# Weights as 16 KB rows in 2 MB units, with modulation and three projections by quarters of D

## The edit

- On the host every weight is laid out so that a 2 MB unit is 128 rows of 16 KB, one row per partition. Before, rows of the units were 8 KB (modulation), 2 KB (projections), 1 KB (compression), and 8 and 4 KB for the experts' first and second weights.
- For the experts a unit is two k-tiles of w1 or four k-tiles of w2, one load of 2 MB in place of two of 1 MB. In memory an expert's w1 has a 64 KB row per partition, w2 one of 32 KB. Semaphores count units.
- The small parameters are packed on the host in three arrays: `columns` (with c), loaded first on SyncE's queue, then x, then the stream; `heads` and `attn_par` are loaded behind the fourth unit.
- The 8 MB of modulation weights come as four units by columns, each with the shift and scale of 256 channels (a quarter of D). Between them come four units with the rows of these 256 channels for the projections kslc, kwin and q0. x is transposed unmodulated, then modulated by quarters, and three projections are accumulated side by side in PSUM, a quarter at a time.

The core of the diff:

```diff
+START_JOBS = [("kslc",), ("kwin",), ("q", 0)]
+NQ = 4
+QK_TILES = KD // NQ
...
-STREAM = [("ada", 0, k) for k in range(4)] + [("kslc",), ("kwin",), ("q", 0), ("q", 1), ("kcmp",), ("lrux", 0)] + [("cmp", k) for k in range(4)]
+STREAM = []
+for _q in range(NQ):
+    STREAM += [("adaq", _q), ("startq", _q)]
+STREAM += [("q", 1), ("kcmp",), ("lrux", 0)] + [("cmp", k) for k in range(4)]
...
+def unit_words(u):
+
+    return {"startq": QK_TILES * len(START_JOBS) * 512, "lrugate": 2048}.get(u[0], 4096)
...
+            sp.dma_start(cols[:, :], columns).then_inc(sem("cols_in"), 16)
+            for t in range(TT):
+                sp.dma_start(xs[:, t, :], x[0, t * P:(t + 1) * P, :]).then_inc(sem(f"x_in{t}"), 16)
...
             for n, u in enumerate(STREAM):
                 if n >= NSLOT:
                     name, value = read_by(STREAM[n - NSLOT])
                     sp.wait_ge(sem(name), value)
...
-                if u[0] == "ada":
-                    sp.dma_start(dst.rearrange("p (k n) -> p k n", k=2), wk(ada_w[0], 2 * u[2], 2, 2048 * u[1], 2048)).then_inc(full, 16)
-                elif u[0] in IN_COL:
-                    sp.dma_start(dst.rearrange("p (k n) -> p k n", k=KD), wk(w_in[0], 0, KD, IN_COL[u[0]] + 512 * u[1], 512)).then_inc(full, 16)
-                elif u[0] in ONE_COL:
-                    sp.dma_start(dst.rearrange("p (k n) -> p k n", k=KD), wk(w_in[0], 0, KD, ONE_COL[u[0]], 512)).then_inc(full, 16)
...
+                words = unit_words(u)
+                sp.dma_start(slot(u)[:, 0:words], stream[n, :, 0:words]).then_inc(sem(f"stream_full{n % NSLOT}"), 16)
+                if u == ("startq", 1):
+                    sp.dma_start(head[:, :], heads).then_inc(sem("head_in"), 16)
+                    sp.dma_start(W1[:, 12224:13248], attn_par).then_inc(sem("attn_par_in"), 16)
...
+            def w1_unit(e, u):
+
+                return (moe_w1[e, :, 2 * u:2 * u + 2, :].rearrange("p k n -> p (k n)") if isinstance(e, int)
+                        else moe_w1[bass.ds(e, 1), :, 2 * u:2 * u + 2, :].rearrange("a p k n -> p (a k n)"))
...
             def load_w1(e, passes):
 
-                for k in range(KD):
+                for u in range(4):
                     if passes is not None:
-                        sp.wait_ge(sem("w1_used"), 8 * passes - (KD - 1 - k))
-                    sp.dma_start(w1v[:, k, :], moe_w1[0, e, k * P:(k + 1) * P, :] if isinstance(e, int)
-                                 else moe_w1[0, bass.ds(e, 1), k * P:(k + 1) * P, :].rearrange("a p n -> p (a n)")).then_inc(sem(f"w1_full{k}"), 16)
+                        sp.wait_ge(sem("w1_used"), 4 * passes - (3 - u))
+                    sp.dma_start(W1[:, 4096 * u:4096 * (u + 1)], w1_unit(e, u)).then_inc(sem(f"w1_full{u}"), 16)
 
             def load_w2(e, passes):
-                for s in range(4):
+                for s in range(2):
                     if passes is not None:
-                        sp.wait_ge(sem("w2_used"), 4 * passes - (3 - s))
-                    src = moe_w2[0, e] if isinstance(e, int) else moe_w2[0, bass.ds(e, 1)].rearrange("a f n -> (a f) n")
-                    sp.dma_start(w2v[:, 2 * s:2 * s + 2, :], wk(src, 2 * s, 2, 0, D)).then_inc(sem(f"w2_full{s}"), 16)
+                        sp.wait_ge(sem("w2_used"), 2 * passes - (1 - s))
+                    sp.dma_start(W2[:, 4096 * s:4096 * (s + 1)], w2_unit(e, s)).then_inc(sem(f"w2_full{s}"), 16)
...
-            for s in (1, 2, 3):
-                sp.dma_start(w2v[:, 2 * s:2 * s + 2, :], wk(moe_w2[0, 0], 2 * s, 2, 0, D)).then_inc(sem(f"w2_full{s}"), 16)
+            sp.dma_start(W2[:, 4096:8192], w2_unit(0, 1)).then_inc(sem("w2_full1"), 16)
 
             sp.wait_ge(sem("wo_full"), 2 * TT)
-            sp.dma_start(w2v[:, 0:2, :], wk(moe_w2[0, 0], 0, 2, 0, D)).then_inc(sem("w2_full0"), 16)
-            for k, dst in enumerate(ahead):
-                sp.dma_start(dst, moe_w1[0, 1, k * P:(k + 1) * P, :]).then_inc(sem(f"w1_early{k}"), 16)
...
+            sp.dma_start(W2[:, 0:4096], w2_unit(0, 0)).then_inc(sem("w2_full0"), 16)
+            for u in range(2):
+                sp.dma_start(ahead[u], w1_unit(1, u)).then_inc(sem(f"w1_early{u}"), 16)
+            sp.dma_start(ahead_chunk, moe_w1[1, :, 4, :]).then_inc(sem("w1_early2"), 16)
+
+            for u in range(2):
+                sp.wait_ge(sem("w1_used"), u + 1)
+                sp.dma_start(W1[:, 4096 * u:4096 * (u + 1)], w1_unit(2, u)).then_inc(sem(f"w1_full{u}"), 16)
+            sp.wait_ge(sem("w1_used"), 3)
+            sp.dma_start(w1v[:, 4, :], moe_w1[2, :, 4, :]).then_inc(sem("w1_full2"), 16)
+            sp.dma_start(w1v[:, 5, :], moe_w1[1, :, 5, :]).then_inc(sem("w1_full2"), 16)
+            sp.wait_ge(sem("w1_used"), 4)
+            sp.dma_start(W1[:, 4096 * 3:4096 * 4], w1_unit(1, 3)).then_inc(sem("w1_full3"), 16)
...
-            a.dma_start(ccol[:, 0:KD], c[0].rearrange("(k p) -> p k", p=P), allow_slow_non_contiguous=True).then_inc(sem("c_in"), 16)
-            for t in range(TT):
-                a.dma_start(xs[:, t, :], x[0, t * P:(t + 1) * P, :]).then_inc(sem("x_in"), 16)
-            for r0, v in ((R_N1, norm1_g), (R_CONVB, conv_b), (R_BA, lru_ba), (R_BX, lru_bx), (R_LAM, lru_lambda), (R_N2, norm2_g)):
-                a.dma_start(praw[r0:r0 + 8, :], v[0].rearrange("(k p) -> k p", p=P)).then_inc(sem("params_in"), 16)
-            a.dma_start(praw[R_CONVW:R_CONVW + 32, :], conv_w[0].rearrange("w (k p) -> (w k) p", p=P)).then_inc(sem("params_in"), 16)
-            a.dma_start(praw[R_ADAB:R_ADAB + 48, :], ada_b[0].rearrange("(k p) -> k p", p=P)).then_inc(sem("params_in"), 16)
...
+            def mod_row(q):
+
+                a.wait_ge(sem("adaq_used"), q + 1)
+                if q >= 1:
+                    a.wait_ge(sem("mod_cols"), q)
+                a.activation(modrow, ps[:, 6, :], ACT.Copy).then_inc(sem("mod_row"), 1)
...
-            pe.wait_ge(sem("cs32"), 1)
-            for k2 in range(4):
-                ada(0, k2, 7)
...
+            def ada_quarter(q):
+
+                s = full(("adaq", q)).rearrange("p (k n) -> p k n", k=KD)
+                for kk in range(2):
+                    for g in range(4):
+                        i = pe.matmul(ps[32 * g:32 * g + 32, 6, :], cs32[:, 2 * g + kk, :], s[:, 2 * g + kk, :],
+                                      start=(kk == 0), stop=(kk == 1), skip_group_check=True)
+                i.then_inc(sem("adaq_used"), 1)
+
+            def mod_columns(q):
+
+                pe.wait_ge(sem("mod_row"), q + 1)
+                for j in range(4):
+                    i = pe.matmul(ps[:, 7, 4 * q + j:4 * q + j + 1], modrow[:, j * P:(j + 1) * P], group_sum, start=True, stop=True, skip_group_check=True)
+                i.then_inc(sem("mod_cols"), 1)
+
+            def start_job(q, n):
+
+                s = full(("startq", q))[:, 0:unit_words(("startq", q))].rearrange("p (j k n) -> p j k n", j=len(START_JOBS), k=QK_TILES)
+                p = (PAIR[0], PAIR[1], Hps)[n]
+                for t in range(TT):
+                    for kk in range(QK_TILES):
+                        k = QK_TILES * q + kk
+                        i = pe.matmul(p[:, t * 512:(t + 1) * 512], hT[:, k, t * P:(t + 1) * P], s[:, n, kk, :],
+                                      start=(k == 0), stop=(k == KD - 1), skip_group_check=True)
+                return i
...
+            pe.wait_ge(sem("xn0"), 1)
+            pe.wait_ge(sem("xn1"), 1)
             for k in range(KD):
                 for t in range(TT):
                     i = pe.transpose(ps[:, k // 2, (k % 2) * T + t * P:(k % 2) * T + (t + 1) * P], xn[:, t, k * P:(k + 1) * P], ident[:, :])
-            i.then_inc(sem("x_turned"), 1)
-
-            pe.wait_ge(sem("params_read"), 1)
-            pe.wait_ge(sem("modrow"), 1)
-            for j in range(4):
-                i = pe.transpose(ps[:, 6, j * P:(j + 1) * P], modrow[:, j * P:(j + 1) * P], ident[:, :])
-            i.then_inc(sem("mod_turned"), 1)
+                if k % 2:
+                    i.then_inc(sem("x_turned"), 1)
+
+            pe.wait_ge(sem("cs32"), 1)
+            ada_quarter(0)
+            mod_columns(0)
+            pe.wait_ge(sem("xT_even"), 2)
+            pe.wait_ge(sem("xT_odd"), 2)
+            for q in range(NQ):
+                pe.wait_ge(sem("hT_quarter"), q + 1)
+                for n in range(len(START_JOBS)):
+                    i = start_job(q, n)
+                    if q == NQ - 1:
+                        i.then_inc(sem("job_full"), 1)
+                    elif n == len(START_JOBS) - 1:
+                        i.then_inc(sem("startq_used"), 1)
+                    if n == 0 and q < NQ - 1:
+                        ada_quarter(q + 1)
+                    if n == 1 and q < NQ - 1:
+                        mod_columns(q + 1)
...
+            def modulate(q):
+
+                v.wait_ge(sem("mod_cols"), q + 1)
+                k = QK_TILES * q
```

(154 more changed lines are left out.)

187 lines of the change are left out of this document (67 added, 120 removed).

## What the kernel has to compute

```python
mod = jnp.einsum('bd,de->be', jax.nn.silu(c), ada_w) + ada_b
shift1, scale1, gate1, shift2, scale2, gate2 = ...
h = rms_norm(x, norm1_g) * (1 + scale1) + shift1
proj = h @ w_in
q, kv, nsa_g, lru_x, lru_g, merge_g = ...
o_nsa = nsa_attention(q, k_cmp, v_cmp, k_slc, v_slc, k_win, v_win, ...)
o_lru = rg_lru_branch(lru_x, lru_g, conv_w, conv_b, ...)
merged = g[:, :, 0] * (o_nsa @ w_branch_out[:NSA_WIDTH]) + g[:, :, 1] * (o_lru @ w_branch_out[NSA_WIDTH:])
x = x + gate1 * (merged @ w_out)
h2 = rms_norm(x, norm2_g) * (1 + scale2) + shift2
x = x + gate2 * moe_ffn(h2, router_w, router_b, moe_w1, moe_b1, moe_w2, moe_b2)
# per expert: act = swiglu(xb @ w1 + b1); act @ w2 + b2, w1 1024x2048, w2 1024x1024
```

## The kernel as it stood

| | before |
|---|---|
| median of 3 runs | 1393.47 us (1392.82 to 1393.74) |
| span of the profiled execution | 1393.0 us |
| times beside it | three runs: 1393.74, 1392.82, 1393.47 us |
| TensorE busy | 1256.5 us (90%) |
| VectorE, ScalarE, GpSimd busy | 339.4, 198.0, 32.9 us |
| DMA | 483.58 MB, mean 347 GB/s, 108269 packets |
| of these, under 8 KB | 72304 packets |
| expert weights, 1 MB loads | 375 to W, 9 to ST |

### One profiled run, no edit

One profiled execution on the slowest core, in us unless ns is written; L12 is line 12 of the kernel. 1 busy time (PEld: TensorE's weight loads), 2 busy tenths in 40 slices (PEclk: granted clock), 3 DMA queues, 4 the chain that ended last, 5 costly groups with the idle time before them and its releaser, 6 DMA issues.

```text
span 1393.0 us, 15495 instructions
## 1 busy us (share of the span) xinstructions
PE 1256.5 (90%) x5835; PEld 593.6 (43%) x5835; DVE 339.4 (24%) x748; ACT 198.0 (14%) x381; POOL 32.9 (2%) x47
## 2 busy tenths in 40 slices
PE   2999999999998899999888899988989988989996
PEld 1458777777753333333333333333333333333332
DVE  0784143333233211121211211111111121121112
ACT  1211443533010100110001100000100000110000
POOL 1700000000000000000000000000000000000000
PEclk9999999999997999999999999999999999999999
DMA  8954665564196889999999999999999999999995
GB/s 331 323 179 155 238 234 180 220 220 161 47 410 277 345 339 418 418 419 417 417 418 418 418 419 418 416 418 418 418 418 419 416 417 418 419 418 419 417 417 201
DMA packets 108269, 483.58 MB, mean 347 GB/s; under 512 B 8384, under 2 KB 18816, under 8 KB 72304
## 3 DMA queue, kind: packets, MB, share of 16 engines
q1 hardware_dynamic: 105712, 479.23, 85.9%
q0 software_dynamic: 992, 2.84, 0.7%
q10 hardware_dynamic: 1536, 1.12, 0.3%
HBM read 482.10 MB, written 1.05 MB: 347 GB/s over the span
## 4 chain that ended last, share of the span: by engine, by line
PE 53%; DMA 24%; SPq 17%; DVE 3%; issue 2%; ACT 1%; ACTq 0%; DVEq 0%
DMA W<-in_moe_w 20%; PE ps L999 16%; SPq L347 11%; PE ps L722 7%; PE ps L1028 6%; SPq L339 5%; PE ps L738 3%; PE ps L1038 2%; PE ps L968 2%; PE ps L902 2%; PE ps L915 2%; PE ps L760 2%; DMA ST<-in_w_in 2%; DMA ccol<-in_c 2%; PE ps L683 1%
## 5 line engine op out<-in xcount | busy, mean ns | idle before, releaser
L999 PE MATMUL ps<-W,ST 128*64 128x512 f32 x2008 | 440.8, 596 | 0.0
L1028 PE MATMUL ps<-W,ST 128*64 128x512 f32 x992 | 234.7, 602 | 48.3 <-DMA W<-in_moe_w 47.6
L999 PEld LDWEIGHTS ps<-W,ST 128*64 128x64 f32 x2008 | 167.0, 138 | 255.4 <-issue 245.9
L1028 PEld LDWEIGHTS ps<-W,ST 128*64 128x64 f32 x992 | 64.9, 136 | 215.9 <-DMA W<-in_moe_w 128.8
L722 PE MATMUL ps<-A,ST 128*128 128x256 f32 x576 | 130.2, 383 | 0.0
L1433 DVE TENSOR_SCALAR A<-ps 128x512 f32<-128x512 f32 x32 | 22.1, 692 | 434.1 <-PE ps L999 434.1
L722 PEld LDWEIGHTS ps<-A,ST 128*128 128x128 f32 x576 | 109.2, 192 | 15.0 <-issue 0.5
L1424 DVE TENSOR_TENSOR ST<-ps,G 128x512 f32<-128x512 f32 x32 | 22.1, 692 | 323.4 <-PE ps L976 323.4
L618 ACT ACTIVATE A<-A 128x512 f32<-128x512 f32 x32 | 20.2, 632 | 480.2 <-DVE A L1433 480.2
L1038 PE MATMUL ps<-ST 64*128 64x512 f32 x256 | 63.6, 615 | 1.4 <-ACT ST L631 1.4
L968 PE MATMUL ps<-A,ST 128*64 128x512 f32 x256 | 62.3, 607 | 0.8 <-DVE ST L1412 0.8
(11 more groups left out here) (324 smaller groups left out, 885.6 us busy)
## 6 DMA issues: line engine op xcount, KB each, us to landing
W<-in_moe_w SPq DMA_DIRECT2D x375, 1024.0 KB, 21.5
ST<-in_w_in SPq DMA_DIRECT2D x13, 2048.0 KB, 12.3
ST<-in_ada_w SPq DMA_DIRECT2D x12, 2048.0 KB, 8.0
ST<-in_moe_w SPq DMA_DIRECT2D x9, 1024.0 KB, 9.7
ST<-in_w_branch_out SPq DMA_DIRECT2D x4, 2048.0 KB, 13.0
ST<-in_cmp_wk SPq DMA_DIRECT2D x4, 1024.0 KB, 5.5
ST<-in_cmp_wv SPq DMA_DIRECT2D x4, 1024.0 KB, 8.0
ST<-in_w_out SPq DMA_DIRECT2D x2, 2048.0 KB, 8.0
```

Of the source, the lines that this page charges most:

```text
L999: i = pe.matmul(Hps[64 * g:64 * g + 64, b * 512:(b + 1) * 512], xT[:, k, :], w[:, cc:cc + 512], start=False, stop=(k == KD - 1), skip_grou ...
L1028: i = pe.matmul(Yps[64 * g:64 * g + 64, :], actT[:, k % 4, 64 * (k // 4):64 * (k // 4) + 64], w[:, g * 512:(g + 1) * 512], start=(k == 0), ...
```

## A guess before measuring

TensorE's waits for first loads were taken to bound the start, full DMA engines the expert loop. 1393.5 - 17 (start) - 20 (loop) + 3 (larger units) = 1359 us, range 1343 to 1375.

## On the chip

Run time went down by 1.1%.

| | before | changed |
|---|---|---|
| median | 1393.14 us (4 runs, 1391.11 to 1393.74) | 1377.53 us (4 runs, 1377.29 to 1378.83) |
| ratio | | 0.9892 (95% interval 0.988 to 0.9903) |
| span of the profiled execution | 1393.0 us | 1375.5 us (its own time 1377.36 us) |
| DMA packets | 108269 | 35244 |
| start of the first product of expert 0 | 433.26 us | 434.00 us |

The kernel became 1.1% faster, 15.6 us. The last two rows of the table say already where: all of it lies behind 434 us, in the expert loop, and nothing of it ahead. The two profiled executions differ by 17.5 us: from the start of expert 0 to the start of the last first product it is 913.31 us before and 893.46 us changed, 19.85 us less; the tail behind it is 1.6 us longer, and the start 0.7 us later.

What follows compares the result with a forecast made beforehand.

Steps and rivals of the forecast that it cites:

- the start's 17 us: Before the experts: smaller first loads let dense projection work begin at about 25 us, so the experts start 17 us earlier.
- The loop's 20 us: Expert loop: longer rows make an expert 29.4 us, 0.7 less, for some 28 experts, 20 us gained.
- The 3 us given back: Expert loads: 2 MB units free buffers later and leave more work behind the last landing, costing 3 us.
- The memory distance: Expert loads: rows 64 KB apart might cost 4%, 1.2 us per expert, ending at 1410 us; chance of slower 0.05.

## Looking back

### Why the kernel gained 15.6 us and not 34

The forecast was 1359 us (1343 to 1375), the sum of 17 us from an earlier start, 20 us from the expert loop, and 3 us given back. The time was 1377.53 us, outside the range; the direction was right.

Nearly the whole miss is one term: without the start's 17 us the sum gives 1393.5 - 20 + 3 = 1376.5 us.

**The main cause of the measured gain is the length of the expert rows.** With 16 KB rows an expert takes 29.36 us, with 8 and 4 KB rows 30.12 us, whether in loads of 1 MB (the kernel before) or of 2 MB (the changed kernel with the old memory layout). With the expert part alone put into the kernel before, it took 1376.12 us, as much as the whole change.

**The loop's 20 us: right.** The forecast of 29.4 us per expert came from the difference between 4 KB and 8 KB rows of before: 0.07 us per MB for half the packets, so half of that for the next halving. Measured: 2.45 us per MB and 29.36 us, and 19.85 us less from the start of expert 0 to that of the last first product. Between the changed kernel and the same with short rows lie 21.1 us of span.

**The 3 us given back: right in kind, its size not settled.** With short rows and 2 MB units the kernel took 1399.78 us, beside 1392.37 of the kernel before on that chip: 7.4 us more by the medians, and 3.6 us by the two profiled spans, of which the start has 0.4, the loop 0.7 and the tail 2.6 us. In the changed kernel the tail is 1.6 us longer than before. What is seen there: the last 2 MB of the second weights can only be fetched when TensorE has used the half that they go to, and TensorE then waits for them 8.77 us. The rest of the 7.4 us was not taken apart.

**The memory distance: no harm.** The rows of an expert's first weights now lie 64 KB apart; this was the strongest way to a slower kernel. The loads ran at 428 GB/s, against 418 before, and at the 2.45 us per MB that the row length alone had forecast, so it costs nothing that shows. No run had 16 KB rows without the distance.

**The start's 17 us: wrong, and this is the step that failed.** It said: the projections stand in one row of the chain of waits, 41.5 us for 96 matmuls from 53.95 us on, so a dense start at 25 us ends them near 75 instead of 95.4 us, some 17 us gained after longer hand-offs, and "TensorE is nearly always busy until the experts, so it passes through". Both halves were wrong.

1. The row was misread. The 96 matmuls of the chain's row at 53.95 us are the last three of four projections; the first had run from 38.18 us. TensorE's timeline shows 128 matmuls from 38.18 to 95.3 us. The gain at the end of the four projections was 95.3 - 84.5 = 10.8 us, although the start came even earlier than forecast (first projection at 19.0 us and not at 25). Set right, the forecast's own numbers give only some 6 us: its three projections end near 75 us, the fourth takes 13.9 us, and this is 89 against 95.3. That the gain was 10.8 us all the same is luck, one error against the other.
2. It did not pass through. TensorE had been 98% busy from 60 to 160 us, and VectorE's chain (q/k norm, rope, rows of the compression) had been ready 13.4 us before TensorE needed it. The change starts that chain no sooner (68.94 instead of 69.33 us: accumulating three projections side by side finishes all of them late), lets TensorE arrive 10.6 us earlier, which alone would have left some 3 to 4 us of slack, and puts GpSimd's bias work on top of the chain: GpSimd waits for the third quarter to be used, its loads take until 77 us, and from 77 to 94 us six VectorE operations take 16.3 instead of 2.6 us. TensorE waits 9.80 us at the compression, and then runs 6 us at a granted clock of 0.53. The experts started at 434.00 us, against 433.26 before.

The Trainium skill, "SBUF — State Buffer", "Who interferes with whom", has the rule: a VectorE instruction with two inputs in SBUF is held up by a GpSimd instruction that reads SBUF, for its whole length, and not by one that only writes. The trace agrees: VectorE's operations of 0.43 us took 1.99 to 4.17 us, about as long as the GpSimd operation beside each (1.89 to 4.12 us), and beside the memset the same operation took 0.43 us.

That GpSimd's placement took the start's gain is shown by moving it: with its bias loads behind the first modulation unit and its operations ahead of the rope, its gate loads and masks behind them, and no other engine's program changed, the wait of 9.80 us was gone, the experts started at 420.35 us, and the kernel took 1366.04 us (ratio 0.981 to the kernel before, beside 0.9892). Of the 12.9 us by which the experts then start ahead of the kernel before, 1.7 us belong to a stretch of low clock that this execution lacked, so the start is worth some 11 us and not 17. With the bias loads at the very start instead, the kernel took 1372.54 us, since the first modulation unit landed later beside them and held the first projection back from 19.0 to 25.3 us.

### What to carry to other kernels

When a stage is made to start earlier, ask of every other engine whether its own chain starts earlier too; that TensorE is 98% busy tells nothing of how much slack the chains beside it have. Work of GpSimd that reads SBUF belongs where VectorE has slack, and a change of what GpSimd waits for can move it onto VectorE's critical stretch. In a row of the chain of waits, look at the count, since it holds only the instructions that lie on the chain: here 96 of 128, one projection fewer than TensorE's timeline has. And for streams that fill the DMA engines, longer rows gain by the packet, but large units cost in the tail, where a buffer is freed only in whole. And when two traces are compared, compare the granted clock of each stretch too: 1.7 us of a gain can be a clock that fell in one execution and not in the other.

### What the runs showed of the hardware

- The cost of a packet goes on at about the same size beyond 8 KB. Per MB, in the loop: 2.555 us with 4 KB rows, 2.49 us with 8 KB rows (what is left of an expert's 30.12 us, 19.9 us, over the eight units of before), 2.45 us with 16 KB rows. The differences are 0.065 us for 8 packets per DMA engine (4 to 8 KB) and 0.04 us for 4 (8 to 16 KB), about 8 to 10 ns each.
- Halving the number of loads at the same rows changed nothing in the loop: 30.12 us per expert with 12 loads and with 6.
- Where VectorE and GpSimd collide, each VectorE operation that is held lasts about as long as the GpSimd operation beside it, whatever its own size, so that short ones pay most: in the kernel before, operations with two inputs of 128x8 elements, 0.17 us alone, took 1.7 to 3.9 us beside the same bias work. With the bias work moved ahead of the rope, two operations with one input of 128x64 and a scalar per partition (0.55 us together in the changed kernel) took 6.11 us beside it, and two with the one input of 128x128 (0.23 us each) 1.94 and 1.92 us, so that not only operations with two full inputs are held up.
- The granted clock can fall while TensorE is busy throughout: behind 32 matmuls of 24 columns it was 0.50 for 2 us in the kernel before (114 to 116 us), in the changed one and in the one with short rows (103 to 105 us), and 1.00 at the same place in the kernel with the expert part alone and in both with the bias work moved. What decides it is not shown.
- Beside the bias loads, three of 32 partitions each on GpSimd's queue, the DMA engines moved 244 to 253 GB/s at a share near 1, where the stream alone moved 429 to 433 GB/s.
